# Mixer B's projections in halves, key turns a piece later, and up-projections inside the last head of mixer A

### Which function is being tuned?

```python
def run_trunk(x, sample, ...):
    for i in range(DEPTH):                      # 4: mixers A, B, A, B
        h = rms_norm(x, norm_mix_g[i])
        ...                                     # o = mixer A or mixer B of h
        x = x + o
        x = x + sq_relu_mlp(rms_norm(x, norm_mlp_g[i]), mlp_w_up[i], mlp_w_down[i])
    return rms_norm(x, final_norm_g), ...
# mixer A, 8 heads, two softmax maps of 64 each, chunk-causal over all keys
    s = jnp.einsum('bqhmd,bkhmd->bhmqk', q, k) * (A_DK ** -0.5)
    p = jax.nn.softmax(s + bias, axis=-1)
    a = p[:, :, 0] - lam * p[:, :, 1]
    o = rms_norm(a @ v, subln_g) * (1.0 - lam_init)        # then o @ w_o
# mixer B, 16 query heads on 2 key heads of 64, window of 128, a sink in each softmax
    s = jnp.einsum('bqngd,bknd->bngqk', q, k) * (B_HD ** -0.5)
    p = jax.nn.softmax(jnp.concatenate([s + bias, sk], axis=-1), axis=-1)[..., :-1]
    o = jnp.einsum('bngqk,bknd->bqngd', p, v)              # then o @ w_o
def sq_relu_mlp(h, w_up, w_down):
    return jnp.square(jax.nn.relu(h @ w_up)) @ w_down      # 1024 -> 4096 -> 1024
```

### What does the change do?

Query and output projections in mixer B become two items of four products each, into one bank. Most key turns are placed one or more fillers behind the projection that they turn. In the eighth head of mixer A, output sums may follow at up to three a turn until those of tiles 0 to 7 are done, and 16 up-projections of the MLP's first token group stand ready to go in after them, up to two a turn; their ReLU goes to a buffer of its own, and in mixer A's layers the products of that group go to the start of the arena. The normalised tiles have four buffers instead of three, and the squares write to one of their own. At the start, 256 bias products of 16 columns become 64 of 64 columns, whose tables are loaded in four copies.

```diff
-NHN = 3
+NHN = 4
...
-        self.pairs = []
+        self.turned = {}
+        self.pairs, self.ahead = [], deque()
...
+
+    def give_ahead(self):
+        order, item = self.order, self.ahead[0]
+        m0, m1 = MOV[0][item[5]]
+        turns = [("NT", ("M", self.li, 0), t) for t in range(m0 // 128, m1 // 128)]
+        if all(turn in order.done for turn in turns) and order.clk >= self.at_turn(turns[-1]) + 4500:
+            self.ahead.popleft()
+            order.put(item, 8 * mm_ns(m1 - m0))
+            self.links()
+            return True
+        return False
+
+    def at_turn(self, turn):
+        return self.turned.setdefault(turn, self.order.clk)
...
-                    sum_rate = 33 / (40 if h < 6 else 28)
+                    sum_rate = 33 / 40 if h < 6 else 0.4
                 if h == 7:
                     st.extend_sums(3)
-                    sum_rate = len(st.sums) / 21
+                    sum_rate = 3.0
+                    st.ahead.extend(("up", li, 0, 0, fcc, m) for m in range(2) for fcc in range(8))
...
-            st.sum_credit += sum_rate
+            if h == 7 and sum_rate == 3.0 and st.sums and st.sums[0][2] == 3 and st.sums[0][3] >= 8:
+                sum_rate, st.sum_credit = len(st.sums) / max(K - k, 1), 0.0
+            st.sum_credit = min(st.sum_credit + sum_rate, 3.0)
...
+        if st.ahead:
+            spread = min(2, -(-len(st.ahead) // max(K - k, 1)))
+            while spread and st.ahead and st.give_ahead():
+                spread -= 1
...
-                    if fq == 0 and fcc == 0:
+                    if ("up", li, tg, fq, fcc, m) in order.done:
+                        continue
+                    if (tg, fq) == (0, 0):
...
-    def kv(t0, t1):
-        for t in range(t0, t1):
+    def kv(*tiles):
+        for t in tiles:
             fills.append((("bKV", li, t), 8 * mm_ns(256)))
-            if t % 2 == 1 or t == 16:
-                fills.append((("bKT", li, t // 2), 4 * mm_ns(128)))
+
+    def kt(pr):
+        fills.append((("bKT", li, pr), 4 * mm_ns(128)))
 
     def q(u, ch):
-        fills.append((("bQ", li, u, ch), 8 * mm_ns(512 if ch < 4 else 64)))
+        if ch == 4:
+            fills.append((("bQ", li, u, 4, 1), 8 * mm_ns(64)))
+        else:
+            fills.extend((("bQ", li, u, ch, part), 4 * mm_ns(512)) for part in range(2))
+
+    def sums(t):
+        if t == 16:
+            fills.append((("bO", li, 16, 1, 1), 8 * mm_ns(512)))
+        else:
+            fills.extend((("bO", li, t, dh, part), 4 * mm_ns(512)) for dh in range(2) for part in range(2))
 
     fills.append((("bCL", li), 0))
-    kv(0, 2)
+    kv(0, 1)
     q(0, 0)
-    kv(2, 6)
+    kt(0)
+    kv(2, 3, 4)
+    kt(1)
+    kv(5)
     q(0, 1)
-    kv(6, 8)
+    kt(2)
+    kv(6, 7)
...
-        if item[0] == "bO":
+        if item[0] == "bO" and item[3:] == (1, 1):
...
-        until(("bQ", li, u, min(qq // 2, 4)))
+        until(("bQ", li, u, min(qq // 2, 4), 1))
...
                 if tg == 0:
                     if u < 7:
                         q(u + 1, 0)
+                        if u % 2 == 0:
+                            kt(3 + u // 2)
+                        kv(8 + u)
                         q(u + 1, 1)
+                        if u == 6:
+                            kv(15, 16)
                     else:
-                        for ch in (2, 3, 4):
-                            q(0, ch)
+                        q(0, 2)
+                        kt(7)
+                        q(0, 3)
+                        kt(8)
+                        q(0, 4)
                         fills.append((("bKC", li), 2 * mm_ns(128)))
-                    if u < 7:
-                        kv(8 + u, 9 + u) if u < 6 else kv(14, 17)
                 else:
-                    fills.append((("bO", li, u), 16 * mm_ns(512)))
+                    sums(u)
                     if u < 7:
                         for ch in (2, 3, 4):
                             q(u + 1, ch)
                     else:
                         for t in TG[1]:
-                            fills.append((("bO", li, t), 16 * mm_ns(512)))
+                            sums(t)
...
+def ahead_of(items):
+    out, last = set(), {}
+    for i, it in enumerate(items):
+        if it[0] == "pv":
+            last[it[1]] = i
+    for i, it in enumerate(items):
+        if it[0] == "up" and i < last.get(it[1], -1):
+            out.add(it)
+    return out
+
+
+AHEAD = ahead_of(ORDER)
...
-        if kind in ("Q", "KV"):
+        if kind in ("Q", "KV", "bQ", "bO"):
             keys = [it[0:4]]
-        elif kind in ("KC", "KT", "T", "O", "bKV", "bKT", "bKC", "bQ", "NP"):
...
             keys = [it]
-        elif kind == "bO":
-            keys = [it + (dh,) for dh in sum_halves(it[2] if kind == "bO" else it[3])]
...
+        elif kind == "up" and it in AHEAD:
+            keys = [it]
...
+    HNB = sb("HNB", [128, 3, D], BF16)
...
+    def junk_ap(ph, t):
+        return norm_extra(ph, 0, 1024 if t < 16 else 512)
...
+        return HNB[:, i, 0:w] if i < 3 else norm_extra(ph, 1, w)
...
+        if li % 2 == 0 and tg == 0:
+            return bf(2 * (fcc * 1024 + c0), c1 - c0)
...
+                if part == 0 or ch == 4:
+                    wait_ring(w)
+                    if u == 0:
+                        wait_norm([(("N", li), t) for t in range(4 * ch, min(4 * ch + 4, NT))])
+                    take(bank)
+                for c in range(8) if ch == 4 else range(4 * part, 4 * part + 4):
...
+                if part == 1:
+                    m.then_inc(t_fill.sem, t_fill.up((li, "bQ", u, ch)))
+                    empties[bank] = (v_fill, (li, "bQ", u, ch))
...
+                    for kk in range(4 * part, 4 * part + 4):
+                        m = pe.matmul(PS[bank][:, :], BOT_ap(kk, t * 128, t * 128 + 128), ring_o(("bo", li, kk // 2), kk % 2, dh),
+                                      start=(kk == 0), stop=(kk == 7))
...
-                for c in range(32 * i, 32 * i + 32):
-                    m = pe.matmul(PS[i][:, (c - 32 * i) * 16:(c - 32 * i) * 16 + 16], ohb[:, 255 - c:383 - c], eft, start=True, stop=True,
+                for c in range(32 * i, 32 * i + 32, 4):
+                    m = pe.matmul(PS[i][:, (c - 32 * i) * 16:(c - 32 * i) * 16 + 64], ohb[:, 255 - c:383 - c], eft, start=True, stop=True,
...
+            act.dma_start(out=ohs[32 * j:32 * j + 32, j:j + 383], in_=ohr_d).then_inc(d_oh.sem, d_oh.up("tab" if j == 3 else j, 16))
...
-                if ph == ("N", 0):
-                    junk = first_junk(t)
-                elif ph[0] == "F":
-                    slot = t % NHN
-                    act.wait_ge(d_nt[slot].sem, d_nt[slot][FINAL_SLOT[slot]])
-                    junk = hn_ap(ph, slot, t)
-                else:
-                    slot = HN_SLOT[(ph, t)]
-                    if HN_AT[(ph, t)] >= NHN:
-                        act.wait_ge(d_nt[slot].sem, d_nt[slot][NT_SEQ[HN_AT[(ph, t)] - NHN]])
-                    junk = hn_ap(ph, slot, t)
-                act.activation(out=junk, in_=x_of(t), func=AF.Square, accum_out=stats[:, t:t + 1]).then_inc(
+                act.activation(out=junk_ap(ph, t), in_=x_of(t), func=AF.Square, accum_out=stats[:, t:t + 1]).then_inc(
...
+                if it in AHEAD:
+                    if it != ("up", li, 0, 0, 0, 0):
+                        act.wait_ge(v_act.sem, v_act[previous_ahead])
+                    act.activation(out=ahead_rel, in_=PS[BANK[it]], func=AF.Relu).then_inc(a_relu.sem, a_relu.up(it[1:]))
+                    previous_ahead = it[1:]
+                    continue
...
+                k = HN_AT[(ph, t)]
+                if k >= NHN:
+                    dve.wait_ge(d_nt[slot].sem, d_nt[slot][NT_SEQ[k - NHN]])
...
+                    dve.tensor_tensor(AT_ap(li, tg, fcc, m0 - c0, m1 - c0), ahead_rel, ahead_rel, ALU.mult).then_inc(v_act.sem, v_act.up(it[1:]))
+                    continue
...
+                pool.wait_ge(t_down.sem, t_down[(li - 1, 0, 3, 7, 1)])
...
-        sp.dma_start(out=tbs, in_=rel_table.ap()).then_inc(d_tab.sem, d_tab.up("t", 16))
-        sp.dma_start(out=tbf, in_=bass.AP(rel_table, 15 * 16, [[0, 32], [1, 16]])).then_inc(d_tab.sem, d_tab.up("far", 16))
-        sp.dma_start(out=ohs[:, 0:383], in_=ohr_d).then_inc(d_tab.sem, d_tab.up("tab", 16))
+        for j in range(4):
+            sp.dma_start(out=tbs[32 * j:32 * j + 32, :], in_=rel_table.ap()).then_inc(d_tab.sem, d_tab.up(("t", j), 16))
```

More of the change, by code:

```diff
@@ L821, in _build @@
     A_STG = A_FIN + 3 * 2064
-    assert 2 * USZ <= A_PT and A_STG + 3 * 2048 <= 72392
-    E2_AT = 72392
+    assert 2 * USZ <= A_PT and A_STG + 3 * 2048 <= 71296
+    E2_AT = 71296
     M_AT = 17096
@@ L836, in _build @@
     B_STG = B_CK + 512
-    N_HN = 66248
-    assert B_QT + 3 * 1024 <= B_OT and B_STG + 2048 <= N_HN and N_HN + NHN * 2048 <= E2_AT
+    N_EXTRA = 66304
+    assert B_QT + 3 * 1024 <= B_OT and B_STG + 2048 <= N_EXTRA and N_EXTRA + 4096 <= E2_AT
     assert E2_AT + 2048 <= ARENA_BYTES
```

(59 more changed lines are left out.)

62 lines of the change are left out of this document (26 added, 36 removed).

### What did one profiled run look like?

One profiled execution on the slowest core, in us unless ns is written; L12 is line 12 of the kernel. 1 busy time (PEld: TensorE's weight loads), 2 busy tenths in 40 slices (PEclk: granted clock), 3 DMA queues, 4 the chain that ended last, 5 costly groups with the idle time before them and its releaser, 6 DMA issues.

```text
span 3500.2 us, 75374 instructions; the slowest of 8 cores (3488.7 to 3500.2 us)
## 1 busy us (share of the span) xinstructions
PE 3275.2 (94%) x24681; PEld 1806.1 (52%) x25056; DVE 1860.0 (53%) x3706; ACT 1462.1 (42%) x2787; POOL 793.2 (23%) x1392
## 2 busy tenths in 40 slices
PE   5999997999998999999989999979999988999999
PEld 4666665444444544444457666644444445444444
DVE  5456666545445664354455666665454466634444
ACT  4566657323114762131246666562222257512222
POOL 2545543101011001111135554431101000011110
PEclk9999998999999999999999999999999999999999
DMA  7524333487555237493673432427666543647563
GB/s 154 81 54 61 58 58 54 59 100 93 76 77 83 40 50 109 56 120 52 89 105 60 65 55 50 67 41 92 93 85 85 71 66 49 79 67 95 107 87 88
DMA packets 478355, 265.42 MB, mean 76 GB/s; under 512 B 217530, under 2 KB 435556, under 8 KB 477988
## 3 DMA queue, kind: packets, MB, share of 16 engines
q0 software_dynamic: 275648, 173.24, 39.4%
q1 hardware_dynamic: 202340, 87.35, 11.9%
HBM read 359.81 MB, written 43.78 MB: 115 GB/s over the span
## 4 chain that ended last, share of the span: by engine, by line
PE 79%; issue 6%; DVE 5%; ACT 4%; DMA 3%; POOL 2%; SPq 0%; DVEq 0%; ACTq 0%; POOLq 0%
PE ps L1344 25%; PE ps L1377 25%; PE ps L1123 6%; PE ps L1168 5%; PE ps L1093 4%; PE ps L1327 3%; PE ps L1140 3%; PE ps L1212 2%; PE ps L1307 2%; ACT ARENA L1493 1%; PE ps L1258 1%; DMA RING<-mlp_w_down 1%; ACT ARENA L1450 1%; DMA RING<-a_w_qkv 1%; PE ps L1271 1%
## 5 line engine op out<-in xcount | busy, mean ns | idle before, releaser
L1344 PE MATMUL ps<-HT,RING 128*128 128x512 bf16 (+1 forms) x5018 | 915.5, 341 | 10.7 <-ACT ARENA L1550 4.1
L1377 PE MATMUL ps<-RING,ARENA 128*128 128x512 bf16 x4010 | 885.4, 379 | 7.9 <-DMA RING<-mlp_w_down 3.3
L1561 DVE TENSOR_TENSOR X<-ps,X 128x512 f32<-128x512 f32 x832 | 569.2, 689 | 578.0 <-PE ps L1377 462.4
L1550 ACT ACTIVATE ARENA<-ps 128x512 f32<-128x512 f32 (+1 forms) x640 | 320.2, 522 | 1243.9 <-PE ps L1344 1234.7
L1344 PEld LDWEIGHTS ps<-HT,RING 128*128 128x128 bf16 x5120 | 431.3, 98 | 493.0 <-issue 11.4
L1838 DVE TENSOR_TENSOR ARENA<-ARENA 128x512 bf16<-128x512 f32 (+1 forms) x640 | 372.0, 598 | 525.9 <-ACT ARENA L1550 525.7
L1377 PEld LDWEIGHTS ps<-RING,ARENA 128*128 128x128 bf16 x4096 | 399.4, 98 | 483.8 <-issue 5.3
L1493 ACT ACTIVATE ARENA<-ps 128x1024 bf16<-128x1024 f32 (+2 forms) x608 | 554.3, 961 | 178.6 <-PE ps L1093 174.8
L1858 POOL DMA_DIRECT2D RING<-mlp_w_up x128 | 112.9, 884 | 1291.3 <-PE ps L1377 434.0
L1123 PE MATMUL ps<-ARENA 128*128 128x129 bf16 x4640 | 337.1, 222 | 15.7 <-DVE ARENA L1695 7.2
L1123 PEld LDWEIGHTS ps<-ARENA 128*128 128x128 bf16 x4640 | 290.0, 99 | 71.8 <-issue 37.1
(11 more groups left out here) (122 smaller groups left out, 2805.2 us busy)
## 6 DMA issues: line engine op xcount, KB each, us to landing
RING<-mlp_w_up POOLq DMA_DIRECT2D x128, 512.0 KB, 9.4
RING<-mlp_w_down POOLq DMA_DIRECT2D x128, 512.0 KB, 16.4
a_k_prompt<-ARENA SPq DMA_DIRECT2D x128, 128.0 KB, 2.0
a_v_prompt<-ARENA SPq DMA_DIRECT2D x128, 128.0 KB, 2.1
RING<-a_w_qkv POOLq DMA_DIRECT2D x48, 256.0 KB, 6.7
RING<-b_w_qkv POOLq DMA_DIRECT2D x18, 512.0 KB, 7.9
X<-x_prompt SPq DMA_DIRECT2D x16, 512.0 KB, 9.2
y_prompt<-ARENA SPq DMA_DIRECT2D x16, 512.0 KB, 2.7
```

Of the source, the lines that this page charges most:

```text
L1344: m = pe.matmul(PS[bank][:, 0:m1 - m0], ring_w(w, 256)[:, c, (fcc % 2) * 128:(fcc % 2) * 128 + 128], hT_ap(c, m0, m1), start=(c == 0), sto ...
L1377: m = pe.matmul(PS[bank][0:R, :], AT_ap(fcc, lc, lc + R), ring_o(w, fcc % 2, dh), start=(fcc == 0), stop=(fcc == 7))
L1550: act.activation(out=rel_ap(relus % 3, m1 - m0), in_=PS[BANK[it]][:, 0:m1 - m0], func=AF.Relu).then_inc(a_relu.sem, a_relu.up(it[1:]))
L1561: return dve.tensor_tensor(X[0:R, t, dh * 512:dh * 512 + 512], PS[bank][0:R, :], X[0:R, t, dh * 512:dh * 512 + 512], ALU.add)
```

### What were the times without the change?

| what | value |
|---|---|
| time, median of 3 | 3805.82 us (3501.64 to 4045.06) |
| profiled execution: its time, its span | 3501.21 us, 3500.2 us |
| TensorE busy | 3275.2 us (94%) |
| VectorE, ScalarE busy | 1860.0, 1462.1 us |
| chain that ended last | PE 79%, issue 6%, DVE 5%, ACT 4%, DMA 3% |
| up-projections, products (L1344) | 915.5 us, mean 341 ns |
| their ReLU on ScalarE (L1550) | mean 522 ns |
| their square on VectorE (L1838) | mean 598 ns |
| mean granted clock, by core | 0.988 to 0.991 |

### What was predicted before the run?

TensorE was taken as the bound, busy for 3275 of 3500 us. Terms 13 + 10 + 1 + 3 = 27 us off 3501.6 gave 3475 us, between 3450 and 3505.

### Did it help?

Run time stayed within half a per cent, down by 0.31%.

The changed kernel took 3488.81 us in its profiled execution (span 3487.6 us) against 3501.21 us before. In some executions of either kernel the cores of a die show a lower granted clock and the time reaches up to 4045 us, so medians are not compared here, and every ratio and range of runs in this document leaves those executions out. The changed kernel's other runs lie between 3486.35 and 3492.41 us, and their ratio to those of the kernel before is 0.9969, with a 95% interval of 0.9955 to 0.9982: 11 us less, where 27 were forecast.

The account below looks back on a forecast made before the run.

Parts of the forecast that it names:

- 13 us at the two ends of mixer A: End of mixer A: early up-projections and earlier output sums take a third of 38.4 us idle, 13 us over both layers.
- 10 us in mixer B: Mixer B: shorter waits of key turns and behind query copies save 5 us a layer, 10 us in all.
- 1 us at the start: Start: most of the 3.9 us gap between bias products goes; waiting for the norm and table loads leave 1 us.
- 3 us from the fourth buffer: Entries to a mixer: a fourth normalised-tile buffer and squares that wait for none give 1 us at each of three.
- the key turns' wait for key copies hidden: Mixer B: key turns wait 4.4 us for key copies made just ahead; a piece in between hides most.
- a third of the waits behind query copies saved: Mixer B: waits behind query copies are 6.2 and 2.1 us, of which halves may save a third.
- The strongest way to a slower kernel: Mixer A: early ReLUs and squares each delay the next scores 1 us, 32 us in all, nothing else won: 3534 us.

### Why was the prediction wrong?

The prediction put the kernel at 3475 us, 27 us faster, from four terms: 13 us at the two ends of mixer A, 10 us in mixer B, 1 us at the start and 3 us from the fourth buffer. It came out at 3486 to 3492 us, 0.9969 of the time before, 11 us faster. The direction and the range held; the size was off by more than half. The term that failed is the first, the 13 us at the ends of mixer A: no idle time was won there, a better clock gave 4.6 us, and the MLPs behind took most of that back.

**The main cause.** The gain comes from mixer B, and mixer A's new order adds nothing to it. With the old order of mixer A put back in the changed kernel the ratio to the kernel before is 0.9960 (0.9943 to 0.9976); with the old order of mixer B put back it is 1.0001 (0.9989 to 1.0012). The intervals of 0.9960 and of the changed kernel's 0.9969 overlap, so the new order of mixer A is not shown to cost anything either.

**Mixer B, forecast 10 us: the size came true, the steps only in part.** The two B layers went from 257.3 and 257.5 us to 250.9 and 250.2 on the mean core, 13.7 us, and 10.2 of them are the order alone, by the run that put it back. The prediction had the key turns' wait for key copies hidden, and a third of the waits behind query copies saved. The first came: in layer 1, core 1, the turns waited for 7.7 us before and for nothing afterwards. But the projections now wait 5.0 us in all for copies to empty their banks, where no line had them before; the scores wait as long as before (4.9 and 4.6 us), now for the turned keys; and the output sums' wait for query copies went from 5.5 to 4.8 us there, on the slowest core from 6.2 to 6.3. Idle time fell from 21.3 to 17.0 us in those 258 and 251 us, and a higher granted clock, 0.99 for 0.97, which the prediction didn't count, gave the rest. So that the sum of the order's effects met 10 us is in part luck. The two parts, wait and clock, are seen at the entry. TensorE's timeline before, core 1:

```profile
1083.89 1.92 PE L1271 MATMUL ps<-RING,HT 128*128 128x256 bf16 x16
1089.08 0.58 PE L1284 MATMUL ps<-ident,ARENA 128*128 128x128 bf16 x4 [3.26 <-DVE ARENA L1799]
1089.79 3.57 PE L1307 MATMUL ps<-HT,RING 128*128 128x512 bf16 x8
```

After, on the same core:

```profile
1089.29 1.92 PE L1333 MATMUL ps<-RING,HT 128*128 128x256 bf16 x16
1093.20 1.89 PE L1370 MATMUL ps<-HT,RING 128*128 128x512 bf16 x8 [1.99 <-ACT ARENA L1602]
1094.92 0.39 PE L1346 MATMUL ps<-ident,ARENA 128*128 128x128 bf16 x4
```

The key turn waited for 3.26 us, and the eight products of the query projection behind it then took 3.57 us. Now they stand ahead of the turn and take 1.89 us, and the turn itself waits for nothing; 1.99 us (the bank) and 1.50 us (scores, for the turned keys) are the waits left at this entry. The granted clock, third number from the end, during those eight products, before and after:

```profile
1089.80:1093.40 3.60, 3.56 (x8) 0.98 (x8) 0.72 (x3) 0.69 (x4) 0.90 (x2) 0.50 1.34 173
...
1093.20:1095.10 1.90, 1.90 (x12) 0.95 (x12) 1.02 (x2) 0.79 (x3) 1.90 (x5) 1.00 0.89 88
```

The prediction priced the wait alone. The eight products at the lower clock cost 1.7 us more, and the sixteen of the next key and value projection as much again (3.60 us at 1094.85, and 1.92 us at 1097.08 in the changed kernel), together about what the wait itself cost. The Trainium skill (TensorE: Matmul & The Clock Gate, Part 1) has two states for the array's clock gate, 1.2 GHz when idle and 2.4 GHz when busy. By that rule the trace agrees: 0.50 and 1.00 of the clock, and 3.57 and 1.89 us for the same eight products. This is one entry on one core. Of the sixteen entries to a B layer (two on each of eight cores) the first 16 us behind the last down-projection had a mean clock below 1.00 in 13 before, in 3 in the changed kernel and in all 16 with mixer B's old order put back; but also in 10 with the new order of mixer B and the old one of mixer A, so the order at the entry alone doesn't keep the clock up.

**The ends of mixer A, forecast 13 us: this is the step that failed.** The prediction took a third of the 38.4 us of idle time there, since sixteen up-projections a layer could fill it. Two parts of that were wrong. First, only eight a layer go in before the mixer ends. Second, and more, filling one wait opened another. From head seven to the first down-projection TensorE idled for 22.1 us before and 22.6 us after on core 1; the mean of the cores is 22.2 and 23.2 us in layer 0, 23.0 and 22.8 in layer 2. Scores wait less for exponentials, and output sums wait for VectorE's adds instead. The eighth head of layer 0 on core 1, before:

```profile
PE ps L1093 <- ACT ARENA L1493: 8.0, 12, 1.6
PE ps L1212 <- DVE X L1561: 2.7, 3, 1.3
```

After:

```profile
PE ps L1274 <- DVE X L1626: 6.3, 7, 1.8
PE ps L1155 <- ACT ARENA L1552: 3.9, 4, 2.0
```

The order moved the sums from head seven into the eighth: VectorE has 45 adds of 685 ns there for 26, and is the fullest helper now, 64.5 of 87.4 us (74%) with ScalarE at 57.4 (66%), where it was 47.3 of 67.8 (70%) with ScalarE at 51.7 (76%). With the adds cut to 64 columns, 20 us less for VectorE, the head was 6.7 us shorter; with the early ReLUs cut, 2.8 us less for ScalarE, it was no shorter; with the sums spread over both heads the wait for adds fell to 1.7 us, others grew, and the end of the mixer was no shorter either. So the prediction looked to ScalarE for what limits the gain, and what the runs show is VectorE's adds of the output sums, for which its sum has no term. That ScalarE's exponentials would not limit it next isn't shown: with the adds cut, the scores' wait for them, 4.5 us, is the longest. And since spreading the adds won nothing, what else holds the end of the mixer stays open. The Trainium skill (Perfetto Trace Analysis, Identifying the Most-Contended Engine) takes the engine with the highest occupancy as the one to work on, and judges TensorE by MFU and weight loads instead (the weight loads are 37.1 of 87.4 us here). By that rule VectorE comes first among the helpers in the changed kernel's eighth head, and the run with the adds cut agrees.

What is left of the gain there, 1.7 and 2.9 us in the two layers once the two half sums that were only moved are counted back, is not idle time; on core 1 the granted clock rose from 0.96 to 0.98. **It is given back in the MLP**: the early up-projections use only the first half of their token group, so all four weight slots they touch (of six) stay held until the second half has run. The loads of the next group then start late. On cores 1, 5 and 7 the second group of up-projections waited 3.8 to 4.7 us for weights, and the first MLP took 434 to 435.5 us for 428.4 on the two cores that didn't wait. Its mean was 431.4 us; with four early up-projections in place of eight it fell to 428.3, 0.9 of it moved half sums, and with the old order of mixer A to 427.8. But the end of mixer A then takes longer again, so the mean core was no faster with four than with eight (3476.8 and 3476.6 us).

**Mean and slowest core.** The mean core gained 17.4 us and the slowest 12.6, and the prediction, from one core's trace, had no term for this. The cores are further apart with the new order of mixer A: by 19.8 to 23.0 us in the changed kernel's runs, by 11.8 to 14.8 with the old order put back. The late weights, which hit some cores and not others, are part of that and not the whole. Core 2 ended last in the profiled execution, 11 us behind the mean core: 5.3 us of it came before the first down-projection and 3.7 in the second mixer A, only 1.6 in the third MLP. What held it up there is not shown.

**The small terms.** The start, forecast 1 us: the 3.9 us gap is gone, but the bias products begin 5.4 us later, and the first exponential came at 45.2 us for 45.5, so nothing to speak of. The buffers, forecast 3 us: the first head of layer 2 takes 81.8 us for 83.4, and 1.6 to 1.9 us a B layer remain when its order is put back, so about 5 us if all of it is theirs; no run took the buffers alone. **The strongest way to a slower kernel**, ReLUs and squares that hold up the scores by 1 us each, didn't come: in the eighth head the scores wait less than before (3.9 us for 8.0), and the kernel is faster.

### What carries over to other kernels?

Filling an idle engine with early work paid nothing here, where the engine that must empty its results was already waited for in that same stretch, at 74% busy. So count the helpers' instructions per stretch, before and after, and not only the idle time of the engine to be filled. Work brought forward also holds what it reads, here four weight slots out of six, and its price shows one stage later, on some cores only. A short wait ahead of a row of large products can cost twice, as the 3.26 us at the entry to mixer B did on core 1: once as idle time and once as products at the lower clock. And when a change helps the mean core more than the slowest, compare all cores by stage.

### What did the runs show of the hardware?

After a wait of 3.26 us, at a granted clock of 0.50, eight products of 512 columns took 3.57 us; in the changed kernel, after a wait of 1.99 us and at 1.00, the same eight took 1.89 us. An add from PSUM to a residual in SBUF took 685 ns for 512 columns and 221 ns for 64. By an estimate from these two, each column costs 464 / 448 = 1.04 ns, and about 155 ns of an add don't depend on the width. And equal cores with equal work came apart where weights arrive just in time: in one execution of the changed kernel the first MLP took 428.4 us on two cores and 434.1 to 435.5 us on three others, and in another run other cores ended last. The kernel before has this too, to a lesser degree: 427.5 us on three cores, 431.5 and 433.4 on two others.
